# Quartered levels, band values in column halves and a third projection bank in a streaming encoder step on eight cores

## The diff under test

- Band values: V is the stationary operand, and two heads write the two column halves (output partitions 0 to 63 and 64 to 127) of one bank, so that the result is already transposed; the weights are normalised on VectorE before they are transposed, where before the result was divided afterwards, and the transposes of the band result in `Join` go.
- Band scores are written in two halves of 320 columns (before 512 and 128).
- Levels 0 to 5 of the recurrence compute only the four 32 x 32 squares on the diagonal of each tile, in column quarters, into `Aq`; `place_quarters` copies them into `At`.
- The sample's values and its recurrence output are written to column quarters, one head each.
- Until the last own unit of keys, projection units rotate over three PSUM banks; the third is the one of attention A's scores. Two groups take their tiles in another order.
- At the start, w_in comes in five parts of 1, 1, 2, 2, 2 row blocks, and x in the same parts on ScalarE's queue. The loads of v, g, the second bias half and the first feed-forward weights are issued later, each behind a step of `mix`.
- The square sums of the feed-forward norm are added up on VectorE, and one matmul with ones follows where eight did. The new states are computed at the same step but read out later.

```diff
-    units = [(GG, 0, t) for t in range(3)] + [(GC, 0, e) for e in range(H)] + [(GQ, 0, t) for t in (2, 0, 1)]
-    units += [(GV, 0, t) for t in (0, 2, 1)] + [(GB, 0, t) for t in (0, 2, 1)] + [(GK, 0, t) for t in (2, 0, 1)]
+    units = [(GG, 0, t) for t in range(3)] + [(GC, 0, e) for e in range(H)] + [(GQ, 0, t) for t in (0, 2, 1)]
+    units += [(GV, 0, t) for t in (0, 2, 1)] + [(GB, 0, t) for t in (0, 2, 1)] + [(GK, 0, t) for t in (0, 2, 1)]
...
+    head_parts = [slice(0, 1), slice(1, 2), slice(2, 4), slice(4, 6), slice(6, 8)]
+    NH = len(head_parts)
...
-    bank_of = {0: "Z", 1: "W", 2: "T"} | {n: i % 2 for i, n in enumerate(full)} | {n: "W" for n in folded_[1:]}
+    three = [n for n in full if n <= at[GK, 0, 1]]
+    bank_of = {0: "Z", 1: "W", 2: "T"} | {n: (0, 1, "Z")[(i - len(three)) % 3] for i, n in enumerate(three)}
+    bank_of |= {n: i % 2 for i, n in enumerate(full[len(three):])} | {n: "W" for n in folded_[1:]}
...
-        for j in range(4):
-            load_x_quarter(j)
-            load_piece(0, j)
...
-                for t in range(2):
-                    sp.dma_start(early["bias"][:, t, :, :], a["bias"][:, t, :, :]).then_inc(loaded[f"bias{t}"], 16)
-                for z in ("v", "g"):
-                    sp.dma_start(early[z][:, 0:2, :], scratch[z][0:OWN, :].rearrange("(t p) n -> p t n", p=P)
-                                 ).then_inc(loaded["v"], 16)
-                    sp.dma_start(early[z][0:NEW, 2, :], scratch[z][OWN:C0, :]).then_inc(loaded["v"], 16)
+                sp.dma_start(early["bias"][:, 0, :, :], a["bias"][:, 0, :, :]).then_inc(loaded["bias0"], 16)
...
+        def load_x(j):
+            s = head_parts[j]
+            act.dma_start(xst[0][:, s, 0:C0], a["x0"][:, s, :]).then_inc(x0_loaded[j], 16)
+
+        for j in range(3):
+            load_x(j)
+        act.wait_ge(init, 2)
+        nc.scalar.activation(lexp[:, :], mhalf[:, 0:H], ACT.Copy)
         act.wait_ge(gcol_loaded, 16)
...
-                early = (first or fresh) and u > HEAD
+                early = u > HEAD and (first and u < at[GV, 0, 0] or fresh and b <= 2)
...
+        sp.wait_ge(a_ready, 4)
+        for z in ("v", "g"):
+            sp.dma_start(early[z][:, 0:2, :], scratch[z][0:OWN, :].rearrange("(t p) n -> p t n", p=P)
+                         ).then_inc(loaded["v"], 16)
+        sp.dma_start(early["v"][0:NEW, 2, :], scratch["v"][OWN:C0, :]).then_inc(loaded["v"], 16)
+        for h in range(H):
+            sp.dma_start(early["g"][h * NEW:(h + 1) * NEW, 2, 0:P], scratch["g"][OWN:C0, h * P:(h + 1) * P]
+                         ).then_inc(loaded["v"], 16)
+        sp.wait_ge(z_ready, 3)
+        sp.dma_start(bias[:, 1, :, :], a["bias"][:, 1, :, :]).then_inc(loaded["bias1"], 16)
...
+            sp.wait_ge(z_ready, 5 + i)
...
-            if turn in (3, 4):
-                ring.split_act(act, 2 * (turn - 3))
-                ring.split_act(act, 2 * (turn - 3) + 1)
+            if turn in (6, 7):
+                ring.split_act(act, 2 * (turn - 6))
+                ring.split_act(act, 2 * (turn - 6) + 1)
...
+            if t < 2:
+                if i == 0:
+                    dst, src = Aq[t][:, :, :], level_out(0, t)[:, :, 0:NEW]
+                    mask = flat(masks[:, 5:7, :]).unsqueeze(1).to_broadcast([P, H, NEW])
+                else:
+                    m, nb = 1 << (i - 1), NEW >> i
+                    dst = right(Aq[t][:, :, :], i)
+                    src = level_out(i, t)[:, :, 0:NEW // 2].rearrange("p h (b t) -> p h b t", t=m)
+                    mask = masks[:, i - 1:i, :].rearrange("p a (b t) -> p a b t", t=m).to_broadcast([P, H, nb, m])
+                return nc.vector.copy_predicated(dst, mask.bitcast(I32), src)
...
+        def place_quarters(t):
+
+            dve.wait_ge(taken, 6)
+            for g in range(4):
+                nc.vector.tensor_copy(At[t][quarter(g), :, quarter(g)], Aq[t][quarter(g), :, :])
...
-        def evacuate(t, h0, h1):
-
-            dve.wait_ge(av_done, FIRST + t * H + h1)
-            nc.vector.reciprocal(rden[:, t, h0:h1], den[:, t, h0:h1]).then_inc(recip, 1)
-            dve.wait_ge(recip, 2 + t + h0 // 2)
-            dst = mixed[t][:, WH + h0 * DH:WH + h1 * DH].rearrange("p (h d) -> p h d", d=DH)
-            nc.vector.tensor_tensor(dst, psO[:, t, h0:h1, :], rden[:, t, h0:h1].unsqueeze(2).to_broadcast([P, h1 - h0, DH]),
-                                    ALU.mult).then_inc(o_out, 1)
+        def normalise(j):
+
+            dve.wait_ge(e_ready, j)
+            t, h = bands[j - FIRST]
+            nc.vector.reciprocal(rden[:, t, h:h + 1], den[:, t, h:h + 1]).then_inc(recip, 1)
+            dve.wait_ge(recip, j)
+            nc.vector.tensor_scalar(wb[j % 2][:, :], wb[j % 2][:, :], rden[:, t, h:h + 1], None, ALU.mult
+                                    ).then_inc(b_normed, 1)
 
...
+            if turn > FIRST:
+                normalise(turn - 1)
...
+            if turn in (6, 7):
+                place_quarters(turn - 6)
...
-                for x0 in range(0, BW, 512):
-                    x1 = min(BW, x0 + 512)
+                for i in range(2):
+                    x0 = t * P + i * BW // 2
                     for z, first in ((qhi, True), (qlo, False)):
-                        last = nc.tensor.matmul(flat(psZ[:, :, :])[:, x0:x1], z[:, h, t * P:(t + 1) * P],
-                                                KTB[:, h, t * P + x0:t * P + x1], start=first, stop=not first)
+                        last = nc.tensor.matmul(psZ[:, i, 0:BW // 2], z[:, h, t * P:(t + 1) * P],
+                                                KTB[:, h, x0:x0 + BW // 2], start=first, stop=not first)
...
-                        last = nc.tensor.matmul(level_out(0, t)[:, h, :], seg(k, t)[:, h, :], seg(q, t)[:, h], start=True, stop=True)
+                        for g in range(4 if t < 2 else 1):
+                            last = nc.tensor.matmul(psA[t][quarter(g), h, 0:NEW], seg(k, t)[:, h, quarter(g)],
+                                                    seg(q, t)[:, h, quarter(g)], start=True, stop=True)
...
-                        last = nc.tensor.matmul(level_out(i, t)[:, h, :], seg(k, t)[:, h, :], queries[:, h], start=True, stop=True)
+                        for g in range(4 if t < 2 else 1):
+                            out_ = level_out(i, t)[quarter(g) if t < 2 else slice(0, NEW), h, 0:NEW // 2]
+                            last = nc.tensor.matmul(out_, seg(k, t)[:, h, quarter(g)], queries[:, h, g * nb:(g + 1) * nb],
+                                                    start=True, stop=True)
             last.then_inc(a_ready, 1)
 
...
-                pe.wait_ge(e_ready, j)
+                pe.wait_ge(b_normed, j - FIRST + 1)
...
+            if j >= FIRST and j % 2 == 0:
+                return
             pe.wait_ge(wT_out, j + 1)
             if j >= FIRST:
                 t, h = bands[j - FIRST]
-                if h == 0:
-                    pe.wait_ge(o_out, t + 1)
-                if (t, h) == (1, 2):
-                    pe.wait_ge(o_out, 3)
+                if j == FIRST + 1:
+                    pe.wait_ge(o_out, 1)
                 for b in range(5):
-                    last = nc.tensor.matmul(psO[:, t, h, :], wT[j % 2][:, b, :],
-                                            kvB[:, t + b, WH + h * DH:WH + (h + 1) * DH], start=b == 0, stop=b == 4)
+                    for i in range(2):
+                        c = WH + (h - 1 + i) * DH
+                        last = nc.tensor.matmul(psO[i * DH:(i + 1) * DH, h // 2, t, :], kvB[:, t + b, c:c + DH],
+                                                wT[i][:, b, :], start=b == 0, stop=b == 4)
             else:
                 cache, new = (cacheA, kvAs) if j == SA else (cacheB, kvBs)
-                for h in range(H):
-                    c = slice(WH + h * DH, WH + (h + 1) * DH)
-                    for b in range(5):
-                        r = P if b < 4 else NEW
+                for b in range(5):
+                    r = P if b < 4 else NEW
+                    for h in range(H):
+                        c = slice(WH + h * DH, WH + (h + 1) * DH)
                         vals = cache[:, b, c] if b < 4 else new[0:NEW, c]
-                        last = nc.tensor.matmul(psO[0:NEW, j, h, :], wT[j % 2][0:r, b, h * NEW:(h + 1) * NEW], vals,
+                        last = nc.tensor.matmul(psO[quarter(h), j, 0, 0:DH], wT[j % 2][0:r, b, quarter(h)], vals,
                                                 start=b == 0, stop=b == 4)
             last.then_inc(av_done, 1)
 
...
+            if n == 0:
+                for h in range(H):
+                    nc.tensor.matmul(psA[2][quarter(h), 0, :], At[2][0:NEW, h, 0:NEW], v[0:NEW, 2, h * P:(h + 1) * P],
+                                     start=True, stop=False)
+                for h in range(H):
+                    last = nc.tensor.matmul(psA[2][quarter(h), 0, :], seg(qp, 2)[:, h, :], Ss[:, h, :], start=False, stop=True)
```

(68 more changed lines are left out.)

122 lines of the change are left out of this document (70 added, 52 removed).

## The program it belongs to

```python
p = rmsnorm(x, norm_mix) @ w_in                      # 1024 -> 3584, split into ten parts
# A: stick-breaking attention, 4 heads x 64, strictly causal
w = exp(log_sigmoid(z) + later)                      # later: sum of log(1 - sigmoid) over later keys
oa = w @ va
# B: chunk band, 4 heads x 64, own chunk of 64 frames and the 8 before it
ob = softmax(qb @ kb.T / 8 + rel_bias) @ vb
# C: gated linear recurrence, 4 heads, key and value dim 128
A[i, j] = sum_k q[i, k] * k[j, k] * exp(G[i, k] - G[j, k])   # j <= i, G = cumsum(log_f)
oc = A @ v + (q * exp(G)) @ S;   S_new = exp(G_last) * S + (k * exp(G_last - G)).T @ v
oc = rmsnorm(oc, onorm_c) * silu(g)
h = x + concat(oa, ob, oc) @ w_o                     # 1024 -> 1024
y = h + relu(rmsnorm(h, norm_ffn) @ w_up) ** 2 @ w_down      # 1024 -> 4096 -> 1024
```

## Where the time went without the edit

| what | value |
|---|---|
| time before, median of 3 | 758.55 us (757.84 to 837.92) |
| profiled execution, its own time | 755.99 us |
| span of its slowest core (core 3) | 754.2 us (cores 747.8 to 754.2) |
| TensorE matmul busy | 727.5 us, 96% |
| VectorE, ScalarE, GpSimd busy | 417.8, 330.8, 104.9 us |
| first projection matmul starts | at 10.57 us, after a wait of 4.80 us |
| TensorE busy, granted clock, 0 to 15 us | 7.96 of 15.00 us, 0.79 |
| the same, 30 to 60 us | 26.23 of 30.00 us, 0.94 |
| the same, 60 to 150 us | 84.96 of 90.00 us, 0.98 |
| VectorE busy, 505 to 510, 510 to 515, 515 to 520 us | 3.47, 4.55, 4.86 of 5.00 us each |
| VectorE busy, 520 to 525, 525 to 530, 530 to 535 us | 1.23, 2.87, 4.42 of 5.00 us each |

### One profiled run, no edit

How to read it: one execution, slowest core, us unless ns; L and a number is a source line. 1 busy time by engine, 2 the same in 40 slices (tenths; PEclk the granted TensorE clock), 3 DMA queues, 4 the chain that set the end, 5 groups by cost and what they waited for, 6 DMA issues and landing times.

```text
span 754.2 us, 12945 instructions; the slowest of 8 cores (747.8 to 754.2 us)
## 1 busy us (share of the span) xinstructions
PE 727.5 (96%) x5136; PEld 653.4 (87%) x5136; DVE 417.8 (55%) x834; ACT 330.8 (44%) x629; POOL 104.9 (14%) x159
## 2 busy tenths in 40 slices
PE   6898989999899999999999999999999999999998
PEld 4776769888798887979889798788999999999998
DVE  4557564454827363635637367667567666654351
ACT  5734644333444343443335144445456556543321
POOL 0001121332212212213222212100100000000000
PEclk8999999999999999999999999999999999999999
DMA  8945821305030303012020036901355555456550
GB/s 247 328 170 169 253 83 62 130 15 196 1 109 4 112 1 94 20 48 66 1 84 1 2 119 186 346 8 55 115 180 185 174 196 190 168 184 200 197 188 15
DMA packets 34812, 92.44 MB, mean 123 GB/s; under 512 B 3296, under 2 KB 19552, under 8 KB 29760
## 3 DMA queue, kind: packets, MB, share of 16 engines
q1 hardware_dynamic: 29712, 85.18, 34.8%
q10 hardware_dynamic: 5040, 6.43, 2.4%
HBM read 83.59 MB, written 8.01 MB: 121 GB/s over the span
## 4 chain that ended last, share of the span: by engine, by line
PE 80%; DVE 2%; issue 2%; ACT 1%; POOL 0%; ACTq 0%; DVEq 0%; POOLq 0%
PE p_psP L293 24%; PE m_psZ L1927 13%; PE m_psW L1927 13%; PE p_psP L1104 11%; PE p_psO L1025 2%; PE p_psW L1013 2%; PE p_psZ L1001 2%; PE p_psS L977 2%; PE m_psA L1582 1%; PE m_psO L1610 1%; PE p_psT L962 1%; PE p_psK L989 1%; DVE p_wlo L736 1%; PE m_psZ L1539 1%; PE m_psW L1597 1%
## 5 line engine op out<-in xcount | busy, mean ns | idle before, releaser
L293 PE MATMUL p_psP<-p_whi,p_xhi 128*128 128x512 f32 x320 | 128.9, 403 | 1.1 <-DVE p_ob L819 1.1
L293 PE MATMUL p_psP<-p_whi,p_xlo 128*128 128x512 f32 x320 | 126.2, 394 | 0.0
L293 PE MATMUL p_psP<-p_wlo,p_xhi 128*128 128x512 f32 x320 | 125.8, 393 | 0.0
L92 ACT ACTIVATE r_whi<-r_wst 128x1024 fp32r<-128x1024 f32 x72 | 73.9, 1049 | 47.9 <-DMA r_wst<-in_w_ff 47.9
L1104 PE MATMUL p_psP<-p_xhi,p_whi 128*128 128x256 f32 (+1 forms) x288 | 86.1, 299 | 6.3 <-DVE p_ob L787 3.0
L99 DVE TENSOR_TENSOR r_wlo<-r_wst,r_whi 128x1024 fp32r<-128x1024 f32 x72 | 85.9, 1219 | 0.0
L1104 PE MATMUL p_psP<-p_xhi,p_wlo 128*128 128x256 f32 (+1 forms) x288 | 83.5, 290 | 0.0
L1104 PE MATMUL p_psP<-p_xlo,p_whi 128*128 128x256 f32 (+1 forms) x288 | 82.9, 288 | 0.0
L293 PEld LDWEIGHTS p_psP<-p_whi,p_xhi 128*128 128x128 f32 x320 | 60.2, 188 | 15.2 <-DVE p_ob L819 1.6
L293 PEld LDWEIGHTS p_psP<-p_whi,p_xlo 128*128 128x128 f32 x320 | 60.1, 188 | 14.1
L293 PEld LDWEIGHTS p_psP<-p_wlo,p_xhi 128*128 128x128 f32 x320 | 60.3, 189 | 12.7
(11 more groups left out here) (310 smaller groups left out, 1776.6 us busy)
## 6 DMA issues: line engine op xcount, KB each, us to landing
r_wst<-in_w_ff SPq DMA_DIRECT2D x36, 1024.0 KB, 4.9
p_wst<-in_w_in SPq DMA_DIRECT2D x32, 512.0 KB, 10.3
p_nat<-in_np SPq DMA_DIRECT2D x14, 512.0 KB, 3.7
p_xst<-in_xp SPq DMA_DIRECT2D x14, 512.0 KB, 6.0
e_bias<-in_bias SPq DMA_DIRECT2D x2, 1280.0 KB, 12.2
scratch_b<-p_ob ACTq DMA_DIRECT2D x6, 256.0 KB, 2.2
e_kvB<-scratch_b SPq DMA_DIRECT2D x1, 1536.0 KB, 8.1
p_xst<-in_x SPq DMA_DIRECT2D x4, 288.0 KB, 8.2
```

The source lines that it names most:

```text
L92: self.nc.scalar.activation(self.whi[z][:, e, :, :], self.wst[z][:, e, :, :], ACT.Copy).then_inc(self.whi_ready, 1)
L293: return nc.tensor.matmul(bank(n)[0:rows(units[n]), :], lhs, rhs, start=start, stop=stop)
```

## Timing with the edit

New time over old: 0.9765, so faster.

| | before | after |
|---|---|---|
| median of all runs | 758.43 us (4 runs) | 741.19 us (4 runs, 738.84 to 753.77) |
| ratio, undisturbed runs | | 0.9765, 95% interval 0.9733 to 0.9796 |
| profiled execution, span of its slowest core | 755.99, 754.2 us | 738.84, 736.7 us (cores 731.6 to 736.7) |
| TensorE busy, matmuls in the trace | 727.5 us, 5136 | 705.1 us, 5406 |
| VectorE busy | 417.8 us | 422.2 us |

What follows compares the result with a forecast made beforehand. TensorE was taken to bound the kernel (busy 727.5 of 754.2 us), VectorE next in the mixing stage. Mixing 5, square sums 3, third bank 4.5 and early start 1.5 make 14 us off 758.55: 744.5 us, range 735 to 752.

Steps and rivals of the forecast that it cites:

- Mixing stage: Stage mixing the head groups: 13 us of TensorE work leaves, only 5 us counted as VectorE was already nearly fully busy.
- Turns 6 to 9: Later turns of the mixing stage: get no faster, perhaps 1 to 2 us slower.
- turns 2 to 5: Earlier turns of the mixing stage: run at VectorE's pace, near 4.2 instead of 4.6 us.
- The price of a level: Recurrence levels in the mixing stage: 72 short instructions at 20 ns, about 1.6 us a level, 3.5 us saved over six.
- A normalisation with its reciprocal: VectorE in the mixing stage: eight normalisations of 640 columns, some 0.8 to 0.9 us each with the reciprocal.
- Band values with V stationary: TensorE in the mixing stage: a pair of heads falls from 2.3 to 1.4 us; four pairs save 3.7 us.
- Sample values: TensorE in the mixing stage: the sample's values and output, spread over four column quarters, should save 6 us.
- Projection stage: Stage before mixing: 4.5 us from the third bank and 1.5 us from an earlier first matmul.
- The third bank: Projection stage: removes most of the 3.0 and 2.1 us evacuation waits, with a little lower clock behind them: 4.5 us.
- The early start: Start of the kernel: smaller first part, x on a second queue, bring the first projection matmul forward 1.5 us.
- Square sums: Feed-forward norm: sixteen TensorE instructions of 0.22 to 0.32 us become two, 3 us saved.

## Review

### Why the prediction was right

Predicted were 744.5 us (735 to 752) from 758.55, measured 741.2. The range held the time and the sum of stages was near, but part of that is luck: one term was too small by 3.5 us, a part worth 5.5 us was not in the sum at all, and 3.6 us that the rest of the change cost were not in it either. The forecast also held a time within 2% of before the likelier (0.55) over one faster by more than 2% (0.42), and 2.3% came.

**The main cause.** The stage that mixes the three head groups fell from 53.86 to 45.32 us (means of the cores), half of the gain, because levels 0 to 5 of the recurrence now compute only their 32 x 32 diagonal squares, four column quarters side by side. With whole tiles put back in these levels alone the stage took 54.10 us and the kernel 750.5, 0.9911 of before (0.9890 to 0.9932) against 0.9765 (0.9733 to 0.9796) changed. By the code a level stands in a serial chain: level, scaling of keys and queries, next level. It is 72 short instructions in 0.9 us where 24 took 2.24. This agrees with the Trainium skill, "TensorEngine Tiling (Array Packing)", section "Tiling Modes", by which different tiles can run their matmuls in parallel. The small squares also save VectorE some 2.5 us of copies (38.69 us busy in the stage against 41.22), and no run separates the two.

**Mixing stage, predicted 5 us, measured 8.5.** The mechanism was right: TensorE's work falls by more than the time, since VectorE becomes the limit in a part of the turns. Predicted were 13 us of TensorE work, 16.9 us of busy time went, and 8.4 us of it came back as idle time. Turns 6 to 9 were to get no faster, and went from 16.8 to 16.3 us, with VectorE busy 4.8 to 4.9 of every 5 us. The term that was mis-sized is that of turns 2 to 5. The prediction set 4.2 us a turn against 4.6 us, which is 1.6 us for the four; its 5 us for the stage does not follow from that. On a core at clock 0.99 the four turns took 16.2 us, a mean of 4.05, but as 5.42, 3.44, 3.85 and 3.48 us, so no one pace ruled them. Turns 2 and 3 had taken 7.65 and 6.52 us before, as they hold the sample's values at 3.2 us each. The first scores of turns 2, 3 and 4 before:

```profile
core 7 of [0, 1, 2, 3, 4, 5, 6, 7], span 748.8 us
...
481.07 0.50 PE L1539 MATMUL m_psZ<-e_KTB,e_qhi 128*128 128x512 f32 x1 [0.19 <-DVE m_nmx L1436]
...
488.72 0.47 PE L1539 MATMUL m_psZ<-e_KTB,e_qhi 128*128 128x512 f32 x1
...
495.24 0.48 PE L1539 MATMUL m_psZ<-e_KTB,e_qhi 128*128 128x512 f32 x1
```

The first scores of turns 2 and 6 in the changed kernel:

```profile
core 7 of [0, 1, 2, 3, 4, 5, 6, 7], span 735.6 us
...
476.91 0.41 PE L1601 MATMUL m_psZ<-e_KTB,e_qhi 128*128 128x320 f32 x1
...
493.10 0.39 PE L1601 MATMUL m_psZ<-e_KTB,e_qhi 128*128 128x320 f32 x1
```

Four turns gave 7.1 us, not 1.6; the two levels ahead of them gave 2 us more, where the sum had none. The price of a level was also too high (1.6 us predicted, 0.9 measured), since it was taken from a row with 32 columns moved, where most levels move 16; and with 1.6 us in place of 2.3 six levels save 4.2 us, not the 3.5 that were put down. A normalisation with its reciprocal was put at 0.8 to 0.9 us and took 0.66.

**Band values with V stationary, the first part of the change, do not help.** They save TensorE 1.1 us for each pair of heads (two times 1.17 before, 1.25 after), as predicted within 0.2 us. But they need eight normalisations on VectorE of 0.66 us, and VectorE is the scarcer engine: with this part alone put back, the stage took 43.35 us, 2.0 less, and with the normalisation merely left out it took 42.74. The Trainium skill says in "TensorEngine Tiling (Array Packing)", section "PSUM Bottleneck", that tiling speeds up TensorE but not the evacuation of PSUM, whose copies may become the limit. Here the limit did move to VectorE, but only in part by such work: of the 4.19 us of its turn 7, the two operations that read PSUM, the reduce and one copy, take about 1.5 us.

**Sample values.** Their 4.4 us of TensorE work went, but did not shorten the kernel: with the old order of loops back, which makes them serial again, it took 739.4 us, ratio 0.9764. Most of the work saved had turned into a wait for VectorE of 1.9 us and into time at a lower clock (0.95 in the mean of the stage, 1.00 with the old order). At a like clock the new order seems worth a little: the stage took 44.23 us on the one changed core at 0.99, and 45.49 us or more with the old order.

**Projection stage, predicted 6 us, measured 5.25, by other parts than named.** The third bank was worth 3.3 us (with two banks 743.7 us, 0.9805), of 4.5 predicted. The largest part was one line that the prediction passed over: ahead of the first product of a block (behind the second) or of a weight load (from the values on), the attention work is no longer done at once but at the fifth of the unit's eight steps, where its inputs are ready. With that line put back the stage was 5.5 us longer and the kernel took 747.7 us, 0.9860. The idle time that it closes was in the profile before, in waits of 1.7, 1.3 and three times about 0.5 us; they are 4.4 of the 6.35 us that TensorE was idle between 150 us and the mixing stage, each too small to be noticed in a list sorted by total. On one core before, 150 us to the mixing stage (in total, times, longest):

```profile
PE p_psW L1013 <- POOL p_u L513: 1.8, 3, 1.3
PE p_psK L989 <- ACT p_ob L601: 1.7, 1, 1.7
PE p_psK L989 <- issue: 1.4, 3, 0.5
```

Bank and line, each measured by putting it back alone, make 8.8 us, and the stage gained 5.25, so some 3.6 us were given back by the rest of the change there, if the two add up. Why is open. There are two candidates. One is the new 4.5 us wait for the copies of the first queries, on all eight cores, and in the kernels with two banks and with the line put back too; whether the order of the tiles or the five-part start makes it was not tried. The other is the clock: between 60 and 150 us the granted clock was 0.97 in the mean of the cores, 0.99 before, which is an estimated 2 us of the 90. The early start itself came (first matmul at 8.18 us instead of 10.79, where 1.5 us were predicted), but only 1.0 us less idle time was left of it and of the bank at 150 us.

**Square sums, predicted 3 us, measured 2.6** as the difference of the last stage, where two instructions stand for sixteen. This part was not undone by itself; with the band values put back the last stage took 218.77 us, 219.05 changed, so those have no share in it.

### What to carry to other kernels

Look for the serial chain before the busiest engine: shortening a step of the chain (the levels) paid about 6 us at a like clock, up to 2.5 of them perhaps by smaller copies on VectorE, while work taken from TensorE beside the chain (band and sample values) paid nothing in the kernel's time and cost where it moved onto VectorE. Sum the idle time by stretches as well as by cause: five waits of 0.5 to 1.7 us, each ahead of the first product of a block or a weight load, could be closed by one line, which was worth 5.5 us. When products go to separate column groups of the array, order the loop so that neighbours in the instruction stream differ in their group.

### What the runs showed of the hardware

- Forty plain-f32 instructions with 32 stationary and 64 moving columns took 3.1 us when ten in a row went to one column quarter, and 0.8 to 0.9 us when the quarters took turns; operands, shapes and output places were the same.
- Seventy-two instructions with 32 stationary and mostly 16 moving columns took 0.74 to 0.9 us, 10 to 13 ns each; with whole tiles 24, of 128 stationary and 64 moving columns, took 2.24 us, 93 ns each.
- In the changed kernel the lower clock appears behind stretches in which TensorE waits, but not behind each of them. The granted clock of one core fell to 0.74 and 0.58, that is largely to 1.2 GHz, in these two stretches, of which the first was busy 3.15 of 5 us and held a wait of 1.85 us:

```profile
core 5 of [0, 1, 2, 3, 4, 5, 6, 7], span 731.6 us
...
475.00:480.00 5.00, 3.15 (x115) 2.83 (x104) 3.30 (x13) 1.29 (x3) 0.00 (x0) 0.74 1.00 340
480.00:485.00 5.00, 5.00 (x128) 4.14 (x128) 4.23 (x13) 1.81 (x6) 0.00 (x0) 0.58 0.27 86
```

  Core 7 of the same execution was busy 2.81 and 3.38 of 5 us from 480 to 490 us and kept 1.00. With the sample values serial, TensorE busy 4.27 and 5.00 of 5 us in the like stretches of core 4, no core left 2.4 GHz in this stage. The idle time of the stage does not order the clocks of the kernels: 7.18 us idle went with 1.00 (sample values serial), 7.07 us with 0.90 (whole-tile levels), 9.42 us with 0.95 (changed). What a lower clock costs: with the band values put back the stage took 41.9 us on the core at 1.00 and 44.3 us on one at 0.92, with like idle time (3.88 and 3.66 us). The Trainium skill describes in "TensorE: Matmul & The Clock Gate", section "A second HAM failure mode: psum-queue depth-cycling", a kernel in which short idle times between groups of matmuls were frequent enough to move the engine back and forth between its two clocks; the trace of core 5 agrees, and core 7 shows that such waits do not always do it.
